# Finer steps beside two mixers' input projections, and the odd projection's last two tiles around its attention's first scores

## The edit

In the even mixer the preparation of TensorE is cut into smaller steps that use banks 4 to 7 in turn: the raw queries are transposed after tiles 4 and 5 (before: after tile 5), the doubled keys and values of the compression after tiles 6 and 7 (before: after 6), the rotated queries after tiles 7 and 8, the rotated keys after tiles 8 and 9, so that a step writes banks that the copies of earlier steps have left. `copied` waits stand before single steps. In the odd mixer the first transposes come after tile 3 (before: after tile 2), and `pe_proj_tok` stops after eight tiles. Tile 8 is then made in bank 2, the attention's first scores follow, then tile 9 in bank 7, the second scores, the first transposes of probabilities, and only then the transposes of the third rotation (queries and key of the chosen-key branch). VectorE does that rotation after the first scores' maximum, and the rest of the choice of keys after that. The columns of vc and vd change places, so that tiles 8 and 9 hold the last part of vd and vc. The amount of arithmetic is the same.

```diff
-        def pe_proj_tok(pe, q, tag, ncol, bank, side):
-            t0 = 10 * (tag == "odin")
-            for g in range(5):
-                w = min(512, ncol - 512 * g)
-                for th in range(2):
-                    t = 2 * g + th
-                    b = t % 4
-                    if t < 4:
-                        for x in bank(b):
-                            q.wait_ge(*x)
-                    else:
-                        q.wait_ge((v_z, a_z)[th], t0 // 2 + t // 2 - 1)
-                    for k in range(8):
-                        n = at[(tag, g, k // 4)]
-                        q.wait_ge(v_wl, n + 1)
-                        q.wait_ge(v_hl, 4 * SPLIT_NORM["nm_0" if tag == "evin" else "nm_1"] + k // 2 + 1)
-                        c = slice((k % 4) * 512, (k % 4) * 512 + w)
-                        ts_ = slice(th * 128, th * 128 + 128)
-                        m = mm3(pe, ps[:, b, 0:w], HH[:, k, ts_], HL[:, k, ts_], hi(n)[:, c], lo(n)[:, c], k == 0, k == 7)
-                    m.then_inc(*q.up(p_pt))
-                    next(side, None)
-                if g == 0:
-                    pe_late_norm(pe, q, "nm_0" if tag == "evin" else "nm_1", columns=True)
-
-        def act_proj_tok(act, q, tag, ncol, Z, side):
+
+        TILES = {"evin": (0, "nm_0", 2468, (0, 1, 2, 3, 0, 1, 2, 3, 0, 1)), "odin": (10, "nm_1", 2340, (0, 1, 2, 3, 0, 1, 2, 3, 2, 7))}
+
+        def pe_proj_tile(pe, q, tag, t):
+            t0, norm, ncol, banks = TILES[tag]
+            g, th = divmod(t, 2)
+            w = min(512, ncol - 512 * g)
+            for k in range(8):
+                n = at[(tag, g, k // 4)]
+                q.wait_ge(v_wl, n + 1)
+                q.wait_ge(v_hl, 4 * SPLIT_NORM[norm] + k // 2 + 1)
+                c = slice((k % 4) * 512, (k % 4) * 512 + w)
+                ts_ = slice(th * 128, th * 128 + 128)
+                m = mm3(pe, ps[:, banks[t], 0:w], HH[:, k, ts_], HL[:, k, ts_], hi(n)[:, c], lo(n)[:, c], k == 0, k == 7)
+            m.then_inc(*q.up(p_pt))
+
+        def pe_proj_tok(pe, q, tag, bank, side, tiles):
+            t0, norm, ncol, banks = TILES[tag]
+            for t in range(tiles):
+                if t < 4:
+                    for x in bank(banks[t]):
+                        q.wait_ge(*x)
+                else:
+                    q.wait_ge((v_z, a_z)[t % 2], t0 // 2 + t // 2 - 1)
+                pe_proj_tile(pe, q, tag, t)
+                next(side, None)
+                if t == 1:
+                    pe_late_norm(pe, q, norm, columns=True)
+
...
         def pe_heads(pe, q, blocks, g0, banks, rows=128):
             for i in range(0, len(blocks), 4):
-                g, b = g0 + i // 4, banks[(i // 4) % 2]
-                if i >= 8:
-                    copied(q, g - 2)
+                g, b = g0 + i // 4, banks[i // 4]
                 for w, z in enumerate(blocks[i:i + 4]):
                     hd_ = z.shape[-1]
                     for r in range(0, rows, hd_):
...
 
...
-        def pe_attention(pe, q, items, i0, s0, PT, first, side=iter(())):
+        def pe_attention(pe, q, items, i0, s0, PT, free, side=iter(())):
+
             n = len(items)
             for i in range(-1, n + 1):
+                free(q, i)
                 if i + 1 < n:
-                    pe_scores(pe, q, items, i + 1, i0, first)
+                    pe_scores(pe, q, items, i + 1, i0)
...
         def pe_even_early(pe, q):
-            for _ in range(5):
+            for _ in range(4):
                 yield
             z_done(q, 0, 2)
-            pe_heads(pe, q, pairs(eZ, 0, 6), 0, [4, 5])
+            pe_heads(pe, q, pairs(eZ, 0, 6)[0:8], 0, [4, 5])
+            yield
+            pe_heads(pe, q, pairs(eZ, 0, 6)[8:12], 2, [6])
             yield
 
             q.wait_ge(g_kv, 4)
-            for i in range(6):
-                if i in (2, 3):
+            for i in range(4):
+                if i:
                     copied(q, i - 1)
-                if i >= 4:
-                    q.wait_ge(a_kt, i - 3)
-                    q.wait_ge(v_kt, i - 3)
-                for a in range(2):
-                    m = pe.transpose(ps[:, KT_BANKS[i], a * 128:(a + 1) * 128], kv2[:, a, i // 3, i % 3].rearrange("p c d -> p (c d)"), ident)
-                m.then_inc(*q.up(p_kt))
-            yield
+                pe_kt(pe, q, i)
+            yield
+            for i in range(4, 6):
+                q.wait_ge(a_kt, i - 3)
+                q.wait_ge(v_kt, i - 3)
+                pe_kt(pe, q, i)
             q.wait_ge(v_ev, 1)
             q.wait_ge(a_kt, 4)
             q.wait_ge(v_kt, 4)
-            pe_heads(pe, q, pairs(eZ, 0, 6), 3, [5, 4])
-            yield
-            q.wait_ge(g_kv, 8)
+            pe_heads(pe, q, pairs(eZ, 0, 6)[0:8], 3, [5, 6])
+            yield
             q.wait_ge(a_kt, 6)
             q.wait_ge(v_kt, 6)
-            pe_heads(pe, q, [kv2[:, th, h // 3, h % 3].rearrange("p c d -> p (c d)") for h in range(6) for th in range(2)], 6, [6, 7])
-            yield
+            pe_heads(pe, q, pairs(eZ, 0, 6)[8:12], 5, [7])
+            q.wait_ge(g_kv, 8)
+            copied(q, 3)
+            pe_heads(pe, q, twice_kv()[0:8], 6, [4, 5])
+            yield
+            copied(q, 4)
+            pe_heads(pe, q, twice_kv()[8:12], 8, [6])
+            yield
+
+        def twice_kv():
+            return [kv2[:, th, h // 3, h % 3].rearrange("p c d -> p (c d)") for h in range(6) for th in range(2)]
+
+        def pe_kt(pe, q, i):
+            for a in range(2):
+                m = pe.transpose(ps[:, KT_BANKS[i], a * 128:(a + 1) * 128], kv2[:, a, i // 3, i % 3].rearrange("p c d -> p (c d)"), ident)
+            m.then_inc(*q.up(p_kt))
+
...
         def dve_even_early(v, q):
             yield
             yield
-            copy_heads(v, q, QN, 12, 0, [4, 5], 1)
+            copy_heads(v, q, QN, 12, 0, [4, 5, 6], 1)
             q.wait_ge(p_hT, 3)
             z_done(q, 0, 3)
             dve_rope(v, q, eZ, 0, 18, 64, 8, eTmp, v_ev)
             yield
-            for w in range(2):
-                for h in range(3):
-                    i = 3 * w + h
-                    q.wait_ge(p_kt, i + 1)
-                    v.tensor_copy(kct[i][64:128, 0:T - 1], ps[64:128, KT_BANKS[i], 1:T]).then_inc(*q.up(v_kt))
+            for i in range(6):
+                dve_kct(v, q, i)
+            copy_heads(v, q, eQT[:, 0:4], 4, 3, [5], 1)
             q.own()
...
-            copy_heads(v, q, eQT, 12, 3, [5, 4], 1)
-            copy_heads(v, q, eKT, 12, 6, [6, 7], 1)
-            yield
-
-        KT_BANKS = (6, 7, 5, 4, 6, 7)
+            yield
+            copy_heads(v, q, eQT[:, 8:12], 4, 5, [7], 1)
+            copy_heads(v, q, eKT, 12, 6, [4, 5, 6], 1)
+            yield
+
+        KT_BANKS = (7, 4, 5, 6, 7, 4)
 
...
+                    if lp == 0:
+                        copied(q, 6 + w)
...
         def pe_odd_early(pe, q):
-            yield
-            yield
+            for _ in range(3):
+                yield
             q.wait_ge(v_rope2, 1)
             pe_heads(pe, q, [oZ[:, th, 64 * p:64 * p + 64] for th in range(2) for p in range(2)] + twice(oZ, 128, 1, 32), 9, [4, 5], 64)
-            yield
             yield
             copied(q, 9)
             copied(q, 10)
...
             pe_heads(pe, q, pairs(oZ, 676, 4), 13, [6, 7])
             yield
 
+        def pe_odd_side(pe, q):
+            pe_proj_tile(pe, q, "odin", 9)
+            yield
+            q.wait_ge(v_z, 10)
+            q.wait_ge(v_rope2, 3)
+            q.wait_ge(a_z, 10)
+            pe_heads(pe, q, pairs(oZ, 1252, 4) + twice(oZ, 1188, 1), 15, [5, 6, 7])
+            yield
+
         def pe_odd(pe, q):
-            q.wait_ge(v_rope2, 3)
-            copied(q, 11)
-            copied(q, 12)
-            pe_heads(pe, q, pairs(oZ, 1252, 4), 15, [4, 5])
-            copied(q, 13)
-            pe_heads(pe, q, twice(oZ, 1188, 1), 17, [6, 6])
-
-            def first(q):
-                z_done(q, 1)
-                for g in range(11, 18):
-                    copied(q, g)
-            pe_attention(pe, q, odd_items, ITEMS0, SECONDS0, oPT, first)
+            q.wait_ge(v_z, 9)
+            pe_proj_tile(pe, q, "odin", 8)
+
+            def free(q, i):
+                if i == -1:
+                    z_done(q, 1, 4)
+                    for g in range(11, 15):
+                        copied(q, g)
+                elif i == 0:
+                    q.wait_ge(v_z, 10)
+                elif i == 1:
+                    copied(q, 16)
+                elif i == 2:
+                    z_done(q, 1)
+                    copied(q, 15)
+                    copied(q, 17)
+            pe_attention(pe, q, odd_items, ITEMS0, SECONDS0, oPT, free, pe_odd_side(pe, q))
 
...
+        def act_odd_side(act, q):
+            act_proj_tile(act, q, "odin", 9, oZ)
+            yield
+            copy_heads(act, q, oQC, 8, 15, [5, 6], 0)
+            yield
+
         def act_odd(act, q):
-            copy_heads(act, q, oQC, 8, 15, [4, 5], 0)
```

(146 more changed lines are left out.)

## The computation

```python
def even_mixer(h, ...):                 # layer 0, after a first feed-forward part
    a_in, q, kc, vc, ksl, vsl, kw, vw, gl = split_cols(h @ w_in, EVEN_SPLITS)   # 2468 columns
    a_out = chunked_gmlp(a_in, sgu_norm, sgu_w, sgu_b)
    b_out = nsa_attention(partial_rope(q), q, compress_blocks(kc), compress_blocks(vc),
                          partial_rope(ksl), vsl, partial_rope(kw), vw, sigmoid(gl))
    return concatenate([a_out, b_out]) @ w_out

def odd_mixer(h, ...):                  # layer 1
    qc, kc, vc, qi, ki, wi, qd, kd, vd = split_cols(h @ w_in, ODD_SPLITS)       # 2340 columns
    c_out = dsa_attention(partial_rope(qc), partial_rope(kc), vc,
                          partial_rope(qi), partial_rope(ki), wi)   # attends to 64 keys chosen by an index score
    d_out = moba_attention(partial_rope(qd), partial_rope(kd), vd)  # causal attention
    return concatenate([c_out, d_out]) @ w_out
```

## Baseline

| | before |
|---|---|
| median of three runs | 1886.6 us (1881.26 to 1894.66) |
| the profiled execution | 1888.56 us, span 1886.8 us |
| TensorE busy | 1738.6 us (92%) |
| VectorE busy | 1306.1 us (69%) |
| ScalarE busy | 897.6 us (48%) |
| chain that ended last, by engine | PE 80%, DVE 14%, ACT 3% |
| mean granted TensorE clock | 0.952 |

### Its profile

How to read it: one execution, slowest core, us unless ns; L and a number is a source line. 1 busy time by engine, 2 the same in 40 slices (tenths; PEclk the granted TensorE clock), 3 DMA queues, 4 the chain that set the end, 5 groups by cost and what they waited for, 6 DMA issues and landing times.

```text
span 1886.8 us, 29024 instructions
## 1 busy us (share of the span) xinstructions
PE 1738.6 (92%) x11822; PEld 1553.8 (82%) x11822; DVE 1306.1 (69%) x2313; ACT 897.6 (48%) x1648; POOL 10.4 (1%) x22
## 2 busy tenths in 40 slices
PE   5999989999998999989899997996797889999997
PEld 5999876899998999967899997995696866666664
DVE  6656845778887888765688876757664756666664
ACT  5444525554445444533554444432421456666652
POOL 0000000000000000000000000000000000000000
PEclk9999999899999999996899998998898889999998
DMA  7554522246664666440446662430001528888871
GB/s 307 231 192 180 225 87 90 95 170 250 246 226 186 234 234 244 173 177 1 157 179 247 236 232 99 170 135 23 23 1 45 223 94 340 333 346 335 335 290 66
DMA packets 48517, 351.79 MB, mean 186 GB/s; under 512 B 5504, under 2 KB 5632, under 8 KB 6144
## 3 DMA queue, kind: packets, MB, share of 16 engines
q1 hardware_dynamic: 47952, 348.07, 48.6%
q10 hardware_dynamic: 432, 1.87, 0.2%
HBM read 348.87 MB, written 1.05 MB: 185 GB/s over the span
## 4 chain that ended last, share of the span: by engine, by line
PE 80%; DVE 14%; ACT 3%; issue 2%; DMA 1%; DVEq 0%; ACTq 0%; SPq 0%
PE ps L391 20%; PE ps L393 19%; PE ps L392 19%; PE ps L2534 6%; DVE WL L385 3%; PE ps L1017 1%; PE ps L1879 1%; PE ps L1859 1%; PE ps L1885 1%; PE ps L945 1%; PE ps L1769 1%; PE ps L984 1%; PE ps L1382 1%; DVE acc L702 1%; DMA ring<-in_w 1%
## 5 line engine op out<-in xcount | busy, mean ns | idle before, releaser
L391 PE MATMUL ps<-HH,WH 128*128 128x256 f32 x1696 | 488.5, 288 | 36.9 <-DVE WL L385 23.6
L385 DVE TENSOR_TENSOR WL<-ring,WH 128x512 fp32r<-128x512 f32 x728 | 448.6, 685 | 63.1 <-ACT WH L377 59.0
L392 PE MATMUL ps<-HL,WH 128*128 128x256 f32 x1696 | 483.5, 285 | 0.0
L393 PE MATMUL ps<-HH,WL 128*128 128x256 f32 x1696 | 483.4, 285 | 0.0
L377 ACT ACTIVATE WH<-ring 128x512 fp32r<-128x512 f32 x728 | 391.4, 617 | 105.5 <-PE ps L393 91.5
L391 PEld LDWEIGHTS ps<-HH,WH 128*128 128x128 f32 x1696 | 324.4, 191 | 39.7 <-DVE WL L385 18.2
L392 PEld LDWEIGHTS ps<-HL,WH 128*128 128x128 f32 x1696 | 324.4, 191 | 0.1
L393 PEld LDWEIGHTS ps<-HH,WL 128*128 128x128 f32 x1696 | 324.3, 191 | 0.0
L2486 DVE TENSOR_TENSOR EL<-ring,EH 128x1024 fp32r<-128x1024 f32 x140 | 164.8, 1220 | 76.9 <-ACT EH L2479 76.9
L391 PE MATMUL ps<-AH,WH 128*128 128x256 f32 x704 | 200.4, 285 | 6.9 <-DVE AL L671 6.9
L392 PE MATMUL ps<-AL,WH 128*128 128x256 f32 x704 | 200.0, 284 | 0.0
(11 more groups left out here) (481 smaller groups left out, 2579.5 us busy)
## 6 DMA issues: line engine op xcount, KB each, us to landing
ring<-in_w SPq DMA_DIRECT2D x292, 1024.0 KB, 5.0
AR<-in_w SPq DMA_DIRECT2D x35, 1024.0 KB, 4.9
cols<-in_s SPq DMA_DIRECT2D x1, 2994.0 KB, 12.8
cons<-in_k ACTq DMA_DIRECT2D x1, 1698.0 KB, 13.7
XT<-in_x SPq DMA_DIRECT2D x1, 1024.0 KB, 5.4
out<-SQ SPq DMA_DIRECT2D x4, 256.0 KB, 2.3
cols<-in_s ACTq DMA_DIRECT2D x1, 126.0 KB, 5.5
pos<-in_p ACTq DMA_DIRECT2D x1, 1.0 KB, 7.6
```

The lines of the kernel that those rows point to most:

```text
L385: ins = v.tensor_tensor(lo(n)[:, s], ring[:, i % RING, s], hi(n)[:, s].bitcast(F32), ALU.subtract)
L391: pe.matmul(out, ah, bh, start=start, stop=False, skip_group_check=skip)
L392: pe.matmul(out, ah, bl, start=False, stop=False, skip_group_check=skip)
L393: return pe.matmul(out, al, bh, start=False, stop=stop, skip_group_check=skip)
```

## On the chip

Faster: a run takes 0.74% less time than it did.

The changed kernel takes 1875.14 us (median of 20 runs, 1862.98 to 1885.47) against 1887.1 us of the kernel before (median of 20 runs, 1880.14 to 1903.47): a ratio of 0.9926, 95% interval 0.9900 to 0.9952, or 14 us less, between 9 and 19 (the two medians lie 12.0 us apart, the two means 14.0). The profiled execution of the kernel after has a span of 1865.9 us and took 1867.73 us, one of its shorter ones; the part on the hardware says what the times of its executions go with.

The account below looks back on a forecast made before the run. TensorE was taken to bound the kernel through both mixers, losing idle time and a low clock behind it. 1886.6 - 5 - 6.5 - 1 = 1874, with a share of the clock's gain 1871 us; 1857 to 1883 eight times in ten.

Parts of the forecast that it names:

- Even mixer: Even projection: TensorE's 3.25 us wait for VectorE's head copy goes, plus 1.7 us of low clock behind it; together about 5 us.
- Odd mixer, first transposes: Odd projection, early: the 3.85 us wait for the first rotation goes, plus 2.7 us of low clock; together about 6.5 us.
- Odd mixer, last tiles: At the odd attention: 1.86 us and 2 to 3 us of waits go, a 3.4 us wait comes; about 1 us gained.
- the clock's gain: Odd attention: tile 9's dense work lifts the 0.50 clock for half of 40 us; up to 10 us more, chance a third.
- The way to a slower kernel: Odd attention: new wait holds the clock low, VectorE's work delays first items; 15 us lost, about 1889 us; slower by over 1%: 0.04.
- Given back later?: Rival for the even mixer's change alone: stage falls 11 us, but time under 4 us, as later stages give it back.

## Review

### Why the prediction was right, and where its terms were off

The prediction was 1871 us with a range of 1857 to 1883; 1875.14 us was measured, 0.74% less than before. It named waits of TensorE in both projections, and the low clock behind them, as what the change removes. That is the main cause of the measured 14 us: the even projection's stage fell from 71.18 to 60.17 us and the odd projection's, up to tile 8, from 59.10 to 51.80 us, 18.3 us together, which lies within the measured 9 to 19. These falls do not hang on single traces: the even stage took 69.59 to 71.18 us in the five traces with the old steps and 60.14 to 60.17 in the five with the new, the odd stage 59.05 to 59.12 us in four and 51.79 to 51.84 in five. A kernel with these two parts and without the moved tiles took 1873.55 us, and the whole change on the same chip 1873.88, beside 1887.2 of the kernel before.

- **Even mixer: right mechanism, half the size.** The prediction counted one wait of 3.25 us, for VectorE's copy of a head, and 1.7 us of low clock behind it, 5 us together; 11.0 us went. TensorE had waited three times more in that stage, 2.52, 0.92 and 0.25 us for ScalarE's copies, and all of it is gone: 6.9 us. The clock was low behind the earlier waits as well (0.82 in the 9.6 us behind that of 2.52 us, 0.95 over the whole stage): the same work kept TensorE busy for 64.22 us before and 60.15 after, 4.1 us where 1.7 was counted. The clock's part varied: in two other traces of the old steps it was 0.98, and the stage 69.6 us. A list of TensorE's waits for the whole stage, and not only the longest one, gives this term.
- **Odd mixer, first transposes: right.** For the wait of 3.85 us for the first rotation and the low clock behind it 6.5 us was predicted; the stage lost 7.3 us: 4.6 of waits, as one of 0.7 us went too, and 2.7 by which TensorE was less long busy with the same work. With this move alone it lost 7.3 us too, and the time then 0.35% (0.10 to 0.60%). Filling that wait with products of no use raised the clock behind it from 0.83 to 1.00 and won 2.4 us although the wait ended no earlier: the clock's part of the term, put at 2.7 us.
- **Odd mixer, last tiles: the new wait was seen, the clock's gain was overrated.** The predicted new wait of 3.4 us, of the first scores for VectorE's copies of heads, came, 3.49 us long. Against it stood the 1.86 us wait for the third rotation and 2 to 3 us of short waits that should go, so 1 us of gain was counted, with a one-in-three chance of up to 10 us from a higher clock. The clock of the stretch from tile 8 to the output projection did rise, from 0.67 to 0.83 in the profiles, and the stretch fell by 6.2 us. But the old order has no fixed length to fall from. The traces of all kernels show it:

| last stretch, tile 8 to output projection | us, in each trace | granted clock |
|---|---|---|
| old order | 67.05, 67.06, 64.36, 62.80, 57.25 | 0.67, 0.67, 0.73, 0.81, 0.88 |
| tiles moved | 60.85, 60.78, 60.84 | 0.83, 0.83, 0.83 |
| tiles moved, copies ahead of the choice of keys | 54.08 | 0.90 |
| old order, waits filled with 78 products | 59.94 | 0.94 |

  The old order's length follows the clock that it happens to get, and with the tiles moved it lay near the middle in all three traces. The waits did not shrink. In the old order's trace at 0.81 TensorE stood idle for 13.9 us of the stretch (62.80 less 48.95 busy), and for 13.9 to 14.0 us in the three traces with the tiles moved, at 0.83, so the waits that went and the one that came paid each other off. This is the row of the old order (columns as in the stages before and after):

```profile
850.17:912.97 62.80, 48.95 (x306) 42.12 (x304) 38.16 (x105) 26.68 (x89) 0.00 (x0) 0.81 0.02 6
```

  The time shows no gain: with the move alone the ratio was 1.0016 (0.9990 to 1.0042), by its interval at most 1.9 us less. One trace suggests that the new wait costs more than it lasts: with VectorE's copies ahead of the choice of keys the wait was gone and the stretch 6.8 us shorter. Whether the time falls as much was not settled.
- **The sum came out near partly by luck**: 6 us too little for the even mixer and 1 us too little for the first transposes stand against 4 us too much for the last tiles (1 us and 3 us as a share of the clock's gain). The stages lost 18.3 us where the time lost 14; the difference lies inside the interval, and what it consists of was not found.
- **The way to a slower kernel**, 15 us lost in the odd attention by late items, did not come: the stretch was 60.8 us in each of three traces, below four of the old order's five.
- **Given back later?** With the even part alone the time fell by 0.27% only (0.04% more to 0.58% less), and the code between the two mixers took 432.45 us against 425.35 in the trace of before. But in other kernels that left the even mixer as it was that code took 427.15 to 430.91 us, and with the new even mixer 425.43 us in one trace. So no give-back is seen in its length; how often each kernel draws the longer lengths was not measured, and that the even part's 11 us reach the time in full is not shown by themselves. With the first transposes added the time fell by 0.81% (0.43 to 1.19%).

### What to carry to other kernels

Where one engine is the bound, list all its waits in a stage, not only the longest, and add the low clock behind them: here 6.9 us of waits cost 11.0. A wait whose producer is only a few us late can be removed by putting one tile of ready work before it: here 3.85 us of wait and 7.3 us of stage went. Moving work that covers another engine's chain uncovers that chain: here it made a new wait of 3.49 us. A stretch of short products with waits in it has no fixed length to gain from: look at it in several traces before its length in one is put into a sum.

### What the runs showed of the hardware

The time of one and the same kernel went with the mean granted clock of its execution: of 20 executions of the changed kernel the shortest took 1862.98 us at 0.963 and the longest 1885.47 us at 0.950. Stretches differed that do the same work in every kernel: the even attention took 65.72 to 79.35 us at a clock of 0.93 to 0.72 (both in kernels with the even mixer of before), and the code between the mixers 425.35 to 432.45 us at 1.00 to 0.98. The scatter of the executions, 22 us, is more than the change moved.

TensorE: Matmul & The Clock Gate, a page of the Trainium skill, says in its section "What's actually happening" that the throttled clock is the default and that activity releases it, and that the monitor runs freely, without regard to when a kernel starts. The trace agrees with the first where products of no use in a wait brought the clock behind it from 0.83 to 1.00; the stretch below does not fit it, as activity went on there and the clock stayed low. The second would fit the scatter of unchanged code, but no run here shows where the monitor stood.

That the clock stayed at 0.50 was not expected. In the odd attention of the kernel before (a stretch of its trace: bounds and length, busy us of TensorE's products, its weight loads, VectorE, ScalarE and GpSimd, then the clock, the DMA's share and its GB/s) TensorE was recorded busy for 31.56 of 32 us with short products, and its clock was 0.51:

```profile
872.00:904.00 32.00, 31.56 (x144) 27.16 (x143) 13.55 (x33) 11.96 (x46) 0.00 (x0) 0.51 0.00 1
```

With 78 products of no use, ahead of the waits there, the stretch from tile 8 to the output projection ran at 0.94 where it had 0.67, in one trace each, and the kernel with them was faster by 0.51% (0.23 to 0.79%). TensorE stood idle for 9.5 us of that stretch with them and for 10.2 us without, so whether fewer idle gaps or the added products themselves kept the clock up was not settled.
